# Differential attention on one core: a head's output passes over the values' high and low parts together, in two PSUM banks

## The edit

The values' high and low parts lie in one tile, `v_both`. For each block one pass multiplies dT's high part by 256 columns, the high and the low part of the values, into two regions of 128 columns, and a second pass adds dT's low part times the values' high part to the first region. Query blocks 0 and 1 go to bank 7, blocks 2 and 3 to bank 6, after the next head's queries have been read out of that bank. VectorE adds the two regions with a reduction for each bank and writes `o_sb`; ScalarE squares from `o_sb` and drops the squares in the banks; VectorE norms `o_sb` in place. "turn A" waits for the squares, since it writes bank 6.

```diff
@@ -264,8 +264,8 @@
         lam_in, at = put("lam_in", at, [P, 4, HD])
         lam_prod, at = put("lam_prod", at, [P, 2, HD])
-        v_hi, at = put("v_hi", area, [P, 2, TB, 2 * VD], F32R)
-        v_lo, at = put("v_lo", at, [P, 2, TB, 2 * VD], F32R)
+        v_both, at = put("v_both", area, [P, 2, 2, TB, 2 * VD], F32R)
+        v_hi, v_lo = v_both[:, 0], v_both[:, 1]
         k_sb, at = put("k_sb", at, [P, 2, TB, 2 * P])
         q_sb, at = put("q_sb", at, [P, 2, TB, 2 * P])
         kq_sq, at = put("kq_sq", at, [P, TB, 2 * P])
@@ -285,6 +285,7 @@
         band = nc.dram_tensor("band", (len(PE_TILES), P, BAND), F32, kind="Internal").ap()
         NORM = 7
         WO_LAST = (4, 5, 6, 2)
+        OUT = (7, 7, 6, 6)
         par_in = sem("par_in")
@@ -361,6 +362,7 @@
         dT_h = sem("dT_h")
         dT_l = sem("dT_l")
         o_done = sem("o_done")
+        o_added = sem("o_added")
         o_squared = sem("o_squared")
         o_root = sem("o_root")
         o_normed = sem("o_normed")
@@ -797,9 +799,9 @@
                     act.wait_ge(turned, 2 * h + 2)
                     act.activation(qT_hi[:, :], bank[6][:, :], ACT.Copy, scale=gq8).then_inc(turned_hi, 1)
                 elif name == "output":
-                    act.wait_ge(o_done, h + 1)
                     for b in range(TB):
-                        got = act.activation(o_sb[:, b, :], bank[7][:, b * VD:(b + 1) * VD], ACT.Square,
+                        act.wait_ge(o_added, 2 * h + b // 2 + 1)
+                        got = act.activation(bank[OUT[b]][:, b % 2 * 2 * VD:b % 2 * 2 * VD + VD], o_sb[:, b, :], ACT.Square,
                                              scale=inv[:, h % 2, b, 0:1], accum_out=o_ms[:, b:b + 1])
                     got.then_inc(o_squared, 1)
                 elif name == "turn output":
@@ -1188,9 +1190,15 @@
                     dve.wait_ge(turned_hi, 2 * h + 2)
                     dve.scalar_tensor_tensor(out=qT_lo[:, :], in0=bank[6][:, :], scalar=gq8,
                                              in1=qT_hi[:, :].bitcast(F32), op0=ALU.mult, op1=sub).then_inc(turned_lo, 1)
+                elif name == "output":
+                    for half in range(2):
+                        dve.wait_ge(o_done, 2 * h + half + 1)
+                        both = bank[OUT[2 * half]][:, :].rearrange("p (b s d) -> p b d s", s=2, d=VD)
+                        dve.tensor_reduce(o_sb[:, 2 * half:2 * half + 2, :], both, AX_X, ALU.add).then_inc(o_added, 1)
                 elif name == "norm output":
                     dve.wait_ge(o_root, h + 1)
-                    dve.tensor_tensor(o_sb[:, :, :], bank[7][:, :].rearrange("p (b d) -> p b d", d=VD),
+                    dve.wait_ge(o_added, 2 * h + 2)
+                    dve.tensor_tensor(o_sb[:, :, :], o_sb[:, :, :],
                                       o_scale.rearrange("p (b d) -> p b d", d=1).broadcast_to([P, TB, VD]),
                                       ALU.mult).then_inc(o_normed, 1)
                 elif name == "turn output":
@@ -1442,14 +1450,18 @@
                     got.then_inc(turned, 1)
                 elif name == "output":
                     pe.wait_ge(dT_l, 3 * h + 3)
-                    pe.wait_ge(turned_lo, min(2 * h + 3, 2 * HEADS))
                     for b in range(TB):
+                        if b % 2 == 0:
+                            pe.wait_ge(turned_lo, min(2 * h + 3 + b // 2, 2 * HEADS))
+                        of = bank[OUT[b]][:, b % 2 * 2 * VD:(b % 2 + 1) * 2 * VD].rearrange("p (s d) -> p s d", s=2)
                         for k in range(b + 1):
                             at = TRI[b] + k * P
-                            for n, (d, v) in enumerate(((dT_hi, v_hi), (dT_hi, v_lo), (dT_lo, v_hi))):
-                                got = pe.matmul(bank[7][:, b * VD:(b + 1) * VD], d[:, at:at + P], v[:, g % 2, k, cols],
-                                                start=(k == 0 and n == 0), stop=(k == b and n == 2), skip_group_check=True)
-                    got.then_inc(o_done, 1)
+                            pe.matmul(of, dT_hi[:, at:at + P], v_both[:, :, g % 2, k, cols], start=(k == 0), stop=(k == b),
+                                      skip_group_check=True)
+                            got = pe.matmul(of[:, 0, :], dT_lo[:, at:at + P], v_hi[:, g % 2, k, cols], start=False,
+                                            stop=(k == b), skip_group_check=True)
+                        if b % 2:
+                            got.then_inc(o_done, 1)
                 elif name == "turn output":
                     pe.wait_ge(o_normed, h + 1)
                     for b in range(TB):
@@ -1461,6 +1473,8 @@
                 elif name.startswith("score"):
                     scores(h, LETTER[name[-1]])
                 elif name == "turn A":
+                    if h:
+                        pe.wait_ge(o_squared, h)
                     turn(h, 0)
                 elif name == "turn B":
                     pe.wait_ge(dT_l, 3 * h + 1)
```

## The computation

```python
def diff_attention(q, k, v, lam):
...
        scores = jnp.einsum('bqhcd,bkhcd->bhcqk', qb, k,
                            preferred_element_type=jnp.float32) * scale
...
        probs = jax.nn.softmax(jnp.where(causal, scores, NEG_INF), axis=-1)
        diff = probs[:, :, 0] - lam * probs[:, :, 1]
        return jnp.einsum('bhqk,bkhe->bqhe', diff, vf)
...
            o = diff_attention(q, k_sh, v_sh, lam)
            o = rms_norm(o, subln_g[j]) * (1.0 - lam_init)
            x = x + (o.reshape(b, s, N_HEADS * V_DIM) @ w_o[j].astype(jnp.float32)).astype(x.dtype)
```

## The kernel as it stood

| | |
|---|---|
| median of three runs | 1231.62 us (1230.75 to 1232.16) |
| the profiled execution, its own time | 1231.28 us |
| its span | 1229.5 us |
| TensorE matmul busy | 1201.1 us, 98% of the span |
| VectorE busy | 788.4 us, 64% |
| ScalarE busy | 504.6 us, 41% |
| GpSimd busy | 61.4 us, 5% |
| share of TensorE in the chain that ended last | 91%; L1450, the output passes, 2% |
| mean granted TensorE clock | 0.992 |

### One profiled run, no edit

The page is one execution under the profiler, slowest core; times in us unless marked ns, Lnnn a source line. Parts: engine busy times, 40 slices in busy tenths (PEclk is TensorE's granted clock), DMA queues, the critical chain, the costliest instruction groups (busy, mean ns, idle before and its releaser), DMA issues.

```text
span 1229.5 us, 16391 instructions
## 1 busy us (share of the span) xinstructions
PE 1201.1 (98%) x6106; PEld 1009.4 (82%) x6106; DVE 788.4 (64%) x1083; ACT 504.6 (41%) x814; POOL 61.4 (5%) x76
## 2 busy tenths in 40 slices
PE   8999969999999999999999999999899999999998
PEld 6888748888888888887999999887688888888887
DVE  6997955577537762676467667765577437753664
ACT  6332154544214431335565656553434224332441
POOL 1000001100000000002212111100000000000000
PEclk9999989999999999999999999998999999999999
DMA  8554702233322232323321222221222323332322
GB/s 296 143 127 114 205 26 69 69 103 102 103 97 78 99 110 96 103 65 107 103 70 35 70 70 69 69 70 35 69 83 88 127 79 103 101 104 69 102 77 94
DMA packets 34614, 116.77 MB, mean 95 GB/s; under 512 B 18304, under 2 KB 18432, under 8 KB 21888
## 3 DMA queue, kind: packets, MB, share of 16 engines
q1 hardware_dynamic: 34560, 116.03, 30.0%
HBM read 109.60 MB, written 6.49 MB: 94 GB/s over the span
## 4 chain that ended last, share of the span: by engine, by line
PE 91%; DVE 5%; ACT 3%; issue 1%; DMA 0%; POOL 0%; SPq 0%; ACTq 0%; DVEq 0%
PE bank L1229 70%; PE bank L1385 9%; PE bank L1302 5%; PE bank L1450 2%; PE bank L1419 1%; DVE w_lo L834 1%; PE bank L1323 1%; PE bank L1293 1%; PE bank L1268 1%; PE bank L1404 1%; DMA w_raw<-stream 0%; ACT prob L788 0%; DVE w_lo L826 0%; ACT xg_hi L568 0%; ACT w_hi L561 0%
## 5 line engine op out<-in xcount | busy, mean ns | idle before, releaser
L1229 PE MATMUL bank<-xg_hi,w_hi 128*128 128x512 f32 x832 | 327.7, 394 | 6.2 <-DVE w_lo L826 3.7
L1229 PE MATMUL bank<-xg_lo,w_hi 128*128 128x512 f32 x832 | 324.3, 390 | 0.0
L1229 PE MATMUL bank<-xg_hi,w_lo 128*128 128x512 f32 x832 | 324.2, 390 | 0.0
L551 ACT ACTIVATE w_hi<-w_raw 128x2048 fp32r<-128x2048 f32 x79 | 150.7, 1907 | 151.1 <-PE bank L1229 147.1
L826 DVE TENSOR_TENSOR w_lo<-w_raw,w_hi 128x2048 fp32r<-128x2048 f32 x79 | 182.6, 2312 | 31.5 <-ACT w_hi L551 31.5
L1229 PEld LDWEIGHTS bank<-xg_hi,w_hi 128*128 128x128 f32 x832 | 156.5, 188 | 41.3 <-DVE w_lo L826 4.1
L1229 PE MATMUL bank<-act_hi,w_hi 128*128 128x512 f32 x448 | 177.1, 395 | 7.5 <-DVE act_lo L979 7.2
L1229 PEld LDWEIGHTS bank<-xg_lo,w_hi 128*128 128x128 f32 x832 | 156.6, 188 | 33.8 <-issue 1.7
L1229 PEld LDWEIGHTS bank<-xg_hi,w_lo 128*128 128x128 f32 x832 | 156.5, 188 | 32.8
L703 ACT ACTIVATE ffn_t<-ffn_u,par 128x512 f32<-128x512 f32 x88 | 72.0, 818 | 268.8 <-DVE ffn_u L1049 268.8
L1229 PE MATMUL bank<-act_lo,w_hi 128*128 128x512 f32 x448 | 175.1, 391 | 0.0
(11 more groups left out here) (160 smaller groups left out, 1448.3 us busy)
## 6 DMA issues: line engine op xcount, KB each, us to landing
w_raw<-stream SPq DMA_DIRECT2D x87, 1024.0 KB, 4.9
band_sb<-band SPq DMA_DIRECT2D x12, 512.0 KB, 7.7
w_raw<-stream SPq DMA_DIRECT2D x8, 768.0 KB, 4.2
band<-band_sb SPq DMA_DIRECT2D x4, 1056.0 KB, 12.1
x<-x_t SPq DMA_DIRECT2D x8, 256.0 KB, 6.3
w_raw<-band SPq DMA_DIRECT2D x4, 512.0 KB, 6.1
out_t<-x SPq DMA_DIRECT2D x8, 256.0 KB, 2.0
w_raw<-stream SPq DMA_DIRECT2D x2, 512.0 KB, 4.9
```

The source lines that it names most:

```text
L551: act.activation(w_hi[:, j, :], w_raw[:, j, :], ACT.Copy).then_inc(w_hi_done, 1)
L1229: got = pe.matmul(out, weights(w, j, k, m), v[:, k, :], start=(k == first and s == 0), stop=(k == last and s == 2), skip_group_check=True)
```

## Expected

TensorE was taken to set the pace around the change; -8.0 us for eight heads' output passes, plus 3 x 1.4 and 0.3 us of waits, made -3.5 us: 1228.1 us, range 1225.3 to 1231.5 us.

## Measured

New time over old: 0.9966, so close to no change.

The changed kernel takes 1227.58 us (median of 7 runs, 1225.92 to 1230.96), the kernel before 1231.87 us beside it: ratio 0.9966 with a 95% interval of 0.9953 to 0.9978, 4.3 us faster. The span of the profiled execution goes from 1229.5 to 1225.8 us.

What follows compares the result with a forecast made beforehand.

Steps and rivals of the forecast that it cites:

- a sum of -3.5 us: Whole kernel: -8.0 us for eight heads' outputs, plus waits of 3 x 1.4 us and 0.3 us, gives -3.5 us.
- The pace of a pass: Head's output on TensorE: 0.12 us per 256-column pass, 0.11 per 128; 2.3 us a head, 1.0 us less.
- The wait for the query bank: TensorE before blocks 2 and 3: waits for VectorE's query read, about 1.4 us in three heads, 0.3 in a fourth.
- That the wait is lost time: Output of the waiting heads: the waits count in full against the gain, 3 x 1.4 + 0.3 us.
- That VectorE's sums cost nothing: VectorE after a head's output: two sums, about 0.65 us each, fall into 5.8 us of idle time, costing nothing.
- The strongest way to the other side: Behind the new 1.4 us gaps: clock falls, three stretches at 3 us, about 1237 us; slower by over 0.2%: chance 0.10.

## Review

### Why the prediction was right

The prediction was 1228.1 us, faster, with a sum of -3.5 us; measured are 1227.58 us and 4.3 us less. The main cause is the one it named: a head's output takes 20 passes where it took 30, 2.26 us where it took 3.30, eight times 1.04 us or 8.3 us, and 4.4 us of that are given back to a wait for the query bank, bank 6, to which blocks 2 and 3 of the output go (three times 1.42 us and 0.16). That leaves 3.9 us; the other 0.4 us are less than the interval of the measurement (0.9953 to 0.9978, or 3 us wide). With the 256-column pass alone taken apart again the kernel took 1237.3 us, 5.6 us more than before the change, and 1236.0 us in a form with the same passes that leaves a product out; with the three waits alone taken away it took 1223.3 us, 8.6 us less than before.

- **The pace of a pass** (0.12 us for 256 columns, 0.11 for 128, so 2.3 us for a head) was right. The reason, which the prediction left open, is by the traces the weight load: loads start 0.11 us apart, and the next pass can start 0.06 us after one over 128 columns when its weights are in. With the values' low part left out, a head's 20 passes of 128 columns took 2.19 us, so the doubled columns of ten passes cost 0.07 us. That rules out the columns; that it is the load is read from the loads' distance, and no run changed the loads alone. The Trainium skill, page "TensorE: Matmul & The Clock Gate", section "LDWEIGHTS (loading the stationary operand)", gives a load of P columns of weights about P / 1.2 ns, whatever the contraction; that makes an estimate of 107 ns for 128. At full clock this case's trace agrees in the distance, with loads and 128-column passes starting 0.11 us apart, while the row of one load lasts 0.19 us; no run here varies the contraction.
- **The wait for the query bank** was put at 1.4 us in three heads and 0.3 us in a fourth. Measured: outputs of 3.68 us in place of 2.26, so 1.42 us in three heads, and 0.16 us in the fourth, about half of what was forecast. That made a waiting head 0.45 us slower than before the change and the heads without a wait 1.0 us faster (distances between output starts 27.32 to 27.77 and 26.32 to 25.29 us). Of the 0.45 us, 0.38 lie in the output; the rest comes 23 us later, at the passes that turn the next head's probabilities, and was not followed.
- **That the wait is lost time**, as the sum took it, was right. With blocks 2 and 3, seven of the ten pairs of passes, put first and into bank 7, and blocks 0 and 1 second into the query bank, the wait shrank from 1.2 to 0.3 us and the distance by 0.92 us; the kernel took 1225.0 us.
- **Where the wait comes from** the prediction did not ask. ScalarE reads the queries only behind squares of 0.84 us that stand ahead of it in program order and wait for a sum of VectorE. The wait is one of order, not of load: with the read put ahead of these squares it was gone in the three heads, and the kernel took 1223.3 us.
- **That VectorE's sums cost nothing** held for the heads between which VectorE was idle: with both sums made twice the kernel took 1227.5 us and no distance between heads moved. Behind the last head's output nothing of other heads covers the chain of sum, squares, root and norm, and there TensorE waits in the changed kernel's profile, 0.6 us, where it did not before. The sums are not the cause: the chain takes 4.22 us after the output where it took 4.12. The twelve passes that cover it took 4.83 us before, mostly at the low clock; with full clock they take 2.8 us, and in the two profiles with full clock there the wait is 1.3 us. So the kernel before would wait there too, an estimated 1.3 us, at full clock.
- **The strongest way to the other side**, a fall of the clock behind the new waits, did not decide the time, but is real. It did not come in the profiled execution of the changed kernel. It came once with the low part left out: behind a wait of 1.2 us that ended at 760.65 us, passes of 256 columns lay 0.12 us apart up to 762.9 us and 0.21 us from 763.1 us on. That made this distance between outputs 28.3 us in place of 27.0. It came once with the pass taken apart, behind the wait of the first head's output, 0.9 us (mean granted clock 0.83 between 650 and 660 us), and made that distance 30.0 us in place of 28.5. So its price was 1.3 and 1.5 us a time, about half of the 3 us that the prediction had set. It came behind 2 of the 15 waits of 0.9 to 1.2 us in five profiles, and the heads' part of the three profiles with shorter waits or none shows no low clock. The waits may bring it; that they do is not shown.
- **The size**: of the 3.7 us between the two profiled spans 2.6 us lie in the seven distances between the heads' outputs. The other 1.1 us are 1.8 us less from the last output's start to the end, and 0.7 us more ahead of the first output. The last output's own gain of 1.0 us is in the 1.8 us; the rest at both ends goes with stretches of low clock that differ from one execution to the next, and was not separated further.

### What to carry to other kernels

Passes over 128 columns here cost hardly less than passes over 256, as we read it because the weight loads set their pace. Where two such products share the stationary operand, the operand that is loaded as weights, one pass can take both moving operands, and the second product is nearly free (0.07 us for ten of them here); a cheap sum on an idle engine puts the parts together. Before a result goes to a bank that something else still uses, look up when the last read of that bank ends in every phase of the schedule, not in one head; if it ends late, first look at what stands ahead of that read in its engine's program, and let the larger part of the work go to the bank that is free. When a change adds a wait that eats half of its gain, the order of two instructions on another engine may give nearly all of it back (4.3 of 4.4 us here).

### What the runs showed of the hardware

The granted clock fell behind idle time of TensorE, but not each time. All eight kernels (before, changed, and six forms of the changed one) have the same two waits of 1.5 and 0.9 us ahead of the last head's output. In six of the eight profiles the clock fell behind them. In the kernel before, it stood at its lower level of 1.2 GHz (passes of 128 columns 0.21 us apart) from 835.3 to about 842.2 us, in the changed kernel from 832.6 to 836.0 us. With blocks 2 and 3 put first, and with the queries read ahead of the squares, it did not fall around that output. Over the whole span the missing clock of the eight profiled executions adds up to between 6.8 and 17.1 us, a spread wider than the 4.3 us that the change itself moves. So single totals are to be read with the granted clock beside them, and the distances between the same two events of each head, which repeat to 0.05 us where the clock is full, say more on a small change than any total.
